# The joints of a two-block transformer kernel: first-half statistics and spread inside the next tiles, second-half work later, a fifth weight tile kept apart

**Profiler page.** How to read it: one execution, slowest core, us unless ns; L and a number is a source line. 1 busy time by engine, 2 the same in 40 slices (tenths; PEclk the granted TensorE clock), 3 DMA queues, 4 the chain that set the end, 5 groups by cost and what they waited for, 6 DMA issues and landing times.

```text
span 2578.9 us, 36129 instructions
## 1 busy us (share of the span) xinstructions
PE 2528.2 (98%) x13942; PEld 2126.1 (82%) x13942; DVE 1620.0 (63%) x2547; ACT 971.3 (38%) x1440; POOL 93.9 (4%) x181
## 2 busy tenths in 40 slices
PE   8999999999999999999999999999999999999997
PEld 6888888888888887669888888888888888888887
DVE  4877656754546557666655566775667877644447
ACT  6233533131312244764332243353222454533224
POOL 0000000000000000000000000000001000000000
PEclk9999999999999999999999999999999999999999
DMA  7332313433333321002545553224446322222232
GB/s 273 123 103 96 122 58 131 164 115 107 115 104 131 109 72 50 1 1 82 197 147 169 173 187 111 98 103 159 163 164 220 122 95 90 82 98 91 98 98 90
DMA packets 83963, 303.68 MB, mean 118 GB/s; under 512 B 9200, under 2 KB 11376, under 8 KB 83568
## 3 DMA queue, kind: packets, MB, share of 16 engines
q1 hardware_dynamic: 58336, 208.92, 23.6%
q0 software_dynamic: 25488, 92.81, 10.8%
HBM read 299.60 MB, written 2.10 MB: 117 GB/s over the span
## 4 chain that ended last, share of the span: by engine, by line
PE 92%; DVE 4%; ACT 2%; issue 1%; DMA 1%; POOL 0%; SPq 0%; POOLq 0%; DVEq 0%; ACTq 0%
PE G L552 20%; PE G L553 20%; PE G L554 20%; PE G L579 5%; PE G L580 5%; PE G L581 5%; PE B L1101 2%; PE G L646 1%; PE G L647 1%; PE G L648 1%; PE G L1063 1%; PE B L1077 1%; PE G L733 1%; PE G L735 1%; PE G L734 1%
## 5 line engine op out<-in xcount | busy, mean ns | idle before, releaser
L1218 ACT ACTIVATE Whi<-Wraw 128x1024 fp32r<-128x1024 f32 x341 | 358.1, 1051 | 420.6 <-DMA Wraw<-wstream_dram 409.2
L1817 DVE TENSOR_TENSOR Wlo<-Wraw,Whi 128x1024 fp32r<-128x1024 f32 x341 | 416.5, 1221 | 132.0 <-ACT Whi L1218 131.1
L552 PE MATMUL G<-h_hi,Whi 128*128 128x512 f32 (+1 forms) x1024 | 360.8, 352 | 2.1 <-DVE Wlo L1817 1.8
L553 PE MATMUL G<-h_lo,Whi 128*128 128x512 f32 (+1 forms) x1024 | 358.2, 350 | 0.0
L554 PE MATMUL G<-h_hi,Wlo 128*128 128x512 f32 (+1 forms) x1024 | 356.6, 348 | 0.0
L552 PE MATMUL G<-hs_hi,Whi 128*128 128x512 f32 x720 | 285.8, 397 | 4.0 <-DVE Wlo L1817 4.0
L553 PE MATMUL G<-hs_lo,Whi 128*128 128x512 f32 x720 | 281.6, 391 | 0.0
L554 PE MATMUL G<-hs_hi,Wlo 128*128 128x512 f32 x720 | 281.1, 390 | 0.0
L552 PE MATMUL G<-hid_hi,Whi 128*128 128x512 f32 (+1 forms) x760 | 278.3, 366 | 0.3 <-DVE X L2857 0.3
L553 PE MATMUL G<-hid_lo,Whi 128*128 128x512 f32 (+1 forms) x760 | 278.6, 367 | 0.0
L554 PE MATMUL G<-hid_hi,Wlo 128*128 128x512 f32 (+1 forms) x760 | 276.3, 364 | 0.0
(11 more groups left out here) (509 smaller groups left out, 4604.5 us busy)
## 6 DMA issues: line engine op xcount, KB each, us to landing
Wraw<-wstream_dram SPq DMA_DIRECT2D x341, 512.0 KB, 3.3
Araw<-adaw_dram POOLq DMA_DIRECT2D x176, 512.0 KB, 3.9
Eraw<-wstream_dram SPq DMA_DIRECT2D x16, 512.0 KB, 5.1
FIRST<-firstw_dram SPq DMA_DIRECT2D x6, 1024.0 KB, 18.9
X<-xin_dram SPq DMA_DIRECT2D x4, 768.0 KB, 6.9
X<-xin_dram SPq DMA_DIRECT2D x2, 1536.0 KB, 7.3
out_dram<-X SPq DMA_DIRECT2D x16, 128.0 KB, 1.7
ROW<-rows_dram SPq DMA_DIRECT2D x2, 768.0 KB, 6.7
```

The source lines that it names most:

```text
L552: pe.matmul(o, wh, hi[:, a:b], start=(k == 0), stop=False)
L553: pe.matmul(o, wh, lo[:, a:b], start=False, stop=False)
L1218: act.activation(hi, raw, ACT.Copy).then_inc(w_hi, 1)
L1817: dve.tensor_tensor(lo, raw, hi.bitcast(F32), ALU.subtract).then_inc(w_lo, 1)
```

**Starting point.**

| what | before |
|---|---|
| median of 3 runs | 2575.6 us (2571.78 to 2588.64) |
| profiled execution, its own time | 2580.6 us |
| span of the profile | 2578.9 us |
| PE busy | 2528.2 us (98%) |
| DVE busy | 1620.0 us (63%) |
| ACT busy | 971.3 us (38%) |
| granted TensorE clock, mean | 0.992 |
| joint 0, from 1180 to 1240 us | PE busy 58.80 us, clock 1.00 |
| joint 1, from 1655 to 1725 us | PE busy 66.59 us, clock 0.98 |
| joint 2, from 2030 to 2090 us | PE busy 54.30 us, clock 0.94 |
| joint 3, from 2170 to 2235 us | PE busy 61.79 us, clock 0.97 |

**Reference program.**

```python
# layer 1 of the first stack, after attention (joint 0)
x = x + mod_x[2] * y_x                                   # y_x = o @ att_w_out
x = x + mod_x[5] * sqrelu_mlp(rms_norm(x, norm2_g[layer]) * (1 + mod_x[4]) + mod_x[3],
                              mlp_w1[layer], mlp_w2[layer])

# second stack: a layer norm behind each residual (joints 1 to 4)
def _layernorm(x, g, b):
    xf = x.astype(jnp.float32)
    mu = jnp.mean(xf, axis=-1, keepdims=True)
    var = jnp.mean(jnp.square(xf - mu), axis=-1, keepdims=True)
    y = (xf - mu) * lax.rsqrt(var + LN_EPS)
    return (y * g.astype(jnp.float32) + b.astype(jnp.float32)).astype(x.dtype)
```

**Patch.** Seen from PE, the statistics of half 0 now stand inside the first tile of half 1 (after piece 4) instead of behind it, and its spread inside the second tile (after piece 4). The statistics of half 1 move from step 3 to step 6 of the staggered first half of `edge_start`, its spread from step 6 to step 10 of 13. DVE takes the residuals and sums of half 1 one step later, between the pieces of half 0, and its variance and reciprocal behind all eight pieces. The low split of the joint's last tile moves ahead of the last residual of half 0, and ACT's high split with it. In three joints the first tile after the joint gets slot 0 of the separate slots, is loaded once the first tile of the joint is done, and is split at the end of the joint. Some lines of the diff that only renumber loads and splits behind this are left out here.

```diff
--- before.py
+++ after.py
@@ -51,7 +51,8 @@
 
 
 JOINTS = (T_AOUT + 4, T_S + N_MIX + 4, T_S + N_S - 4, T_S + N_S + N_MIX + 4)
-APART = {t0 + j: (j, t0) for t0 in JOINTS for j in range(4)}
+EXITS = {t0 + 8: t0 + 1 for e, t0 in enumerate(JOINTS) if e != 2}
+APART = {t0 + j: (j, t0 - 3) for t0 in JOINTS for j in range(4)} | {t: (0, free) for t, free in EXITS.items()}
 AHEAD = {t0 + j for t0 in JOINTS for j in range(4, 8)}
 
 
@@ -416,7 +417,7 @@
         def w_after(t):
 
             if is_apart(t):
-                return At(APART[t.c][1] - 3)
+                return At(APART[t.c][1])
             return t + (-7 if t.i is None and t.c in AHEAD else -3)
 
         def unit(t):
@@ -464,7 +465,7 @@
 
             def load_joint(t0):
 
-                for t in range(t0, t0 + 8):
+                for t in range(t0, t0 + (9 if t0 + 8 in EXITS else 8)):
                     sp.wait_ge(w_hi, t - 3)
                     wait(sp, tile_done, w_after(At(t)))
                     sp.dma_start(w_of(At(t))[0], wstream[unit(t)]).then_inc(w_raw[t % 4], 16)
@@ -547,7 +548,10 @@
                 for a, b in parts(rng):
                     for k in range(kt):
                         hi, lo = src(k)
-                        wh, wl = Whi[:, s, k * P:(k + 1) * P], Wlo[:, s, k * P:(k + 1) * P]
+                        if is_apart(t):
+                            wh, wl = [w[:, k * P:(k + 1) * P] for w in w_of(t)[1:]]
+                        else:
+                            wh, wl = Whi[:, s, k * P:(k + 1) * P], Wlo[:, s, k * P:(k + 1) * P]
                         o = ps(G[t % 2], a, b)
                         pe.matmul(o, wh, hi[:, a:b], start=(k == 0), stop=False)
                         pe.matmul(o, wh, lo[:, a:b], start=False, stop=False)
@@ -689,19 +693,19 @@
                             wait(pe, tile_free[t % 2], t // 2)
                         for k in range(kt):
                             last = part_product(t, src, p, k, kt, k == 0, k == kt - 1)
+                            if p == 1 and j == 0 and k == 4:
+                                edge_stats(e, 0)
+                            if p == 1 and j == 1 and k == 4:
+                                edge_spread(e, 0)
                         last.then_inc((e_a_done, tile_done)[p], 1)
-                        if p == 1 and j == 0:
-                            edge_stats(e, 0)
-                        if p == 1 and j == 1:
-                            edge_spread(e, 0)
 
             def edge_start(e, t0, src, sset):
 
                 for p, lag in ((0, A_LAG), (1, B_LAG if e else B_LAG0)):
                     for n in range(KD + lag[3]):
-                        if p == 0 and n == 3:
+                        if p == 0 and n == 6:
                             edge_stats(e, 1)
-                        if p == 0 and n == 6:
+                        if p == 0 and n == KD + 2:
                             edge_spread(e, 1)
                         for u in range(4):
                             k = n - lag[u]
@@ -1405,13 +1409,14 @@
                 if e < 4:
                     split_hi(At(t0 + 6))
                 square_a(1)
+                if e < 4:
+                    split_hi(At(t0 + 7))
                 square_a(2)
                 square_a(3)
+                std(0)
                 square_b(0)
-                std(0)
-                if e < 4:
-                    split_hi(At(t0 + 7))
-                square_b(1)
+                if e == 4:
+                    square_b(1)
                 if e == 4:
                     upper(0, 0)
                     upper(0, 1)
@@ -1428,17 +1433,20 @@
                     return
                 upper(0, 0)
                 upper(0, 1)
-                square_b(2)
+                square_b(1)
                 upper(0, 2)
                 upper(0, 3)
-                square_b(3)
+                square_b(2)
                 upper(0, 4)
                 upper(0, 5)
-                std(1)
+                square_b(3)
                 upper(0, 6)
                 upper(0, 7)
+                std(1)
                 for k in range(KD):
                     upper(1, k)
+                if t0 + 8 in EXITS:
+                    split_hi(At(t0 + 8))
 
             def rms_upper(p, k):
 
@@ -2115,18 +2123,18 @@
                 middle(5)
                 residual(2, 0)
                 add(0, 5)
+                if e < 4:
+                    split_lo(At(t0 + 7))
                 residual(3, 0)
                 add(0, 6)
                 add(0, 7)
+                variance(0)
                 residual(0, 1)
+                invert(0)
                 add(1, 4)
-                variance(0)
-                invert(0)
-                if e < 4:
-                    split_lo(At(t0 + 7))
-                residual(1, 1)
-                add(1, 5)
                 if e == 4:
+                    residual(1, 1)
+                    add(1, 5)
                     dve.wait_ge(e_spread, 2 * e + 1)
                     shift(0, 0)
                     shift(0, 1)
@@ -2150,31 +2158,35 @@
                 shift(0, 0)
                 shift(0, 1)
                 lower(0, 0)
+                residual(1, 1)
                 shift(0, 2)
                 lower(0, 1)
-                residual(2, 1)
-                add(1, 6)
+                add(1, 5)
                 shift(0, 3)
                 lower(0, 2)
-                residual(3, 1)
-                add(1, 7)
+                residual(2, 1)
                 shift(0, 4)
                 lower(0, 3)
+                add(1, 6)
                 shift(0, 5)
                 lower(0, 4)
-                variance(1)
+                residual(3, 1)
                 shift(0, 6)
                 lower(0, 5)
-                invert(1)
+                add(1, 7)
                 shift(0, 7)
                 lower(0, 6)
                 lower(0, 7)
+                variance(1)
+                invert(1)
                 dve.wait_ge(e_spread, 2 * e + 2)
                 shift(1, 0)
                 for k in range(1, KD):
                     shift(1, k)
                     lower(1, k - 1)
                 lower(1, KD - 1)
+                if t0 + 8 in EXITS:
+                    split_lo(At(t0 + 8))
 
             def rms_shift(p, k):
...
```

More of the change, by code:

```diff
@@ L494, in _ @@
             load_joint(T_AOUT + 4)
-            stream(T_AOUT + 12, T_S)
+            stream(T_AOUT + 13, T_S)
             for l in range(2):
@@ L506, in _ @@
                 if l == 0:
-                    stream(t0 + N_MIX + 12, t0 + N_S - 4)
+                    stream(t0 + N_MIX + 13, t0 + N_S - 4)
                     load_joint(t0 + N_S - 4)
                 else:
-                    stream(t0 + N_MIX + 12, t0 + N_S)
+                    stream(t0 + N_MIX + 13, t0 + N_S)
             for p in range(2):
@@ L1337, in chunk @@
                         g = e_tile(t, j) if group else ps(G[t % 2], a0, b0)
-                        evac(t, split=not (c0 == 0 and j < (1 if rng == FULL else 2)))
+                        evac(t, split=not (c0 == 0 and j < (1 if rng == FULL else 3)))
                         act.activation(T[:, j % 2, a0:b0], g, ACT.Relu).then_inc(tile_free[t % 2], 1)
@@ L1784, in _ @@
                         fn = NF * l + 8 * c0 + j
-                        evac(t, split=c0 > 0 or j > 0)
+                        evac(t, split=c0 > 0 or j > 1)
                         g = e_tile(t, 2 * j) if c0 == 0 and j < 2 else ps(G[t % 2], NC, NT)
@@ L2011, in chunk @@
                         hn = At(h0_ + CH * c0 + j, i, CH)
-                        if c0 > 0 or j >= (1 if rng == FULL else 2):
+                        if c0 > 0 or j >= (1 if rng == FULL else 3):
                             split_lo(t + 2)
@@ L2734, in _ @@
                 for t in range(N_MIX):
-                    if l == 0 or t > 1:
+                    if l == 0 or t > 2:
                         split_lo(At(t0 + t + 2))
+                    elif t == 1:
+                        split_lo(At(t0 + 4))
                     if t == 0:
@@ L2814, in _ @@
                         fn = NF * l + 8 * c0 + j
-                        if c0 > 0 or j > 0:
+                        if c0 > 0 or j > 1:
                             split_lo(t + 2)
```

**After the run.** Change in run time: +0.28%.

The changed kernel took 2587.49 us (median of 20 runs, 2580.47 to 2594.03), the kernel before 2580.69 us in the same comparison (median of 20 runs, 2571.78 to 2588.64). The ratio is 1.0028, with a 95% interval of 1.0019 to 1.0038: slower by 7.2 us (2580.69 x 0.0028), of which the interval leaves 4.9 to 9.8 us.

What follows compares the result with a forecast made beforehand. PE bounds the kernel, its order of work against DVE's setting its idle time at the joints. Joints and end cost 12 us, PE's clock 2 us: 2575.6 + 14 = 2589.6 us; predicted 2589 us, range 2574 to 2602 us.

Steps and rivals of the forecast that it cites:

- The main cause: Joints: half 1's spread at step 10 comes late on PE, which starves about 0.5 us at each of eight pieces.
- joint 1: Joint 1, read in detail and carried to the other joints: net loss of 2.5 us.
- joint 3: Joint 3: the same net loss as at joint 1, 2.5 us.
- end of the kernel: End of the kernel: 0 to 1 us gained.
- clock, all joints: PE's clock, which fell to 0.94 in the joint that idled most: 2 us added to the loss.
- How soon half 0 is done: Joint 1: half 0 is made about 1 us sooner, putting half 1's spread at 1693.9 us.
- the statistics of half 0: Joint 1: 1.06 us earlier on PE, they meet a sum not yet ready; PE gains a wait of about 1 us.
- Joints 0 and 2: Joints 0 and 2: some 4 us lost, through faster consumption of half 1 or a sum already late.
- The slot apart: Behind joint 1: removes the 1.10 us wait; about 0.7 us of that is left once the bank must be free.
- The rival: Half 0 and behind joints: low parts come sooner, PE's waits go, starvation is shorter, for 2568 us; no separate chance given.

**Why the prediction was right in direction and twice too large.**

The forecast was 2589 us, 14 us more than before; the kernel came out 7.2 us slower. That the time itself, 2587.49 us, lies so near 2589 us is luck: the forecast started from 2575.6 us, and the kernel before took 2580.69 us in the comparison.

**The main cause was named and holds.** The forecast said that the spread of half 1, put at step 10 of the staggered first half, stands too late on PE, so that DVE and ACT, which need 10.7 us for the eight pieces of half 1, deliver them late and PE starves. In the changed kernel the scale was ready at 1691.06 us in joint 1, and DVE stood 4.08 us for PE's spread. The first two tiles of half 1, 5.7 us of matmuls without a gap before, took 9.6 us; the forecast had counted 4 us of starvation (0.5 us at each of eight pieces). With the spread alone moved from step 10 to step 8 the changed kernel's ratio to the kernel before fell from 1.0028 to 0.9993, 9.0 us. With the same spread alone moved from step 6 to step 10 in the kernel before, it took 2589.17 us against 2574.12 us, 15.4 us more.

The Trainium skill, TensorE: Matmul & The Clock Gate, section "Step-by-step: what each phase is for", says that matmuls stay in program order and only weight loads are pulled ahead. The trace agrees: PE stood 0.28 us at 1700.03 us for a later piece while the third and fourth tile, behind it in the program, had the earlier pieces ready.

Stretch by stretch, each beginning with its joint, the forecast and the two profiled executions compare as follows. The last column is half of the time that PE was busy at half clock, after less before:

| stretch, us | forecast | measured | of which clock |
|---|---|---|---|
| joint 0 | +4 | +1.7 | 0 |
| joint 1 | +2.5 | +2.5 | 0 |
| joint 2 | +4 | +1.9 | -1.6 |
| joint 3 | +2.5 | +0.1 | -1.7 |
| end of the kernel | -1 to 0 | +1.1 | 0 |
| clock, all joints | +2 | in the rows above | -3.3 in all |

Without the clock the measured rows add up to 10.6 us, against 12 us in the forecast.

**The term that was mis-sized: the clock.** The forecast added 2 us for a lower clock of PE. The clock went the other way. In the kernel before, PE stood 1.11, 0.58 and 0.27 us in half 0 of joint 1, and 3.4 us at half clock began at 1686.2 us, during which a 128x256 matmul started every 0.21 us and not every 0.12 us; that costs some 1.6 us. Joint 3 did the same after waits of 1.10, 0.58 and 0.28 us, and joint 2 had 6.8 us at half clock. In the changed kernel joint 3 has none, joint 2 has 3.4 us, and the 3.4 us of joint 1 come only behind its eight tiles. The gain of 3.3 us in place of a loss of 2 us is most of the 6.8 us by which the forecast was too large. It is no accident of the profiled execution: the mean granted clock was 0.9937 over the 20 runs of the changed kernel and 0.9921 over 27 runs of the kernel before, which is worth about 4 us in 2580 us (an estimate that takes PE as busy throughout).

Which part of the change raises the clock is narrowed by the other runs, but none has it alone. Three kernels keep the residuals of half 1 in their old places: the kernel before, at a mean of 0.9921, the same with the late spread, at 0.9916 (5 runs), and the same with the part behind the joints, at 0.9915 (11 runs). Three have them in the new places: the changed kernel, at 0.9937, the same with the spread two steps earlier, at 0.9936 (11 runs), and the same with the statistics of half 0 put back, at 0.9943 (11 runs). So it is neither the late spread nor the slot apart nor the early statistics of half 0. What remains is that DVE takes the residuals and sums of half 1 later, with the statistics of half 1 later on PE.

**How soon half 0 is done.** The forecast counted 1 us gained there. Taken back by the 2.1 us that joint 1 began later (1657.6 against 1655.5 us), PE reached half 1 at 1694.8 us; the forecast had 1696.6 us for it, and the kernel before some 1697.6 us. Of the nearly 3 us, 1.2 us are shorter waits: those for a piece of half 0 were 0.34 and 0.19 us where they had been 1.11 and 0.27 us, the wait of 0.58 us for the statistics of half 1 is gone, and the statistics of half 0 made PE wait 0.27 us, where the forecast had 1 us. The rest is the half clock that does not fall there. The spread of half 1 came at 1692.0 us by the same clock, not 1693.9 us, and the last low part at 1703.7 us, not 1705.6 us: 2 us late and not 4 us. The first two tiles of half 1 ended 1.2 us later than before, not 3 us.

**Joint 1 is right partly by luck.** Its total came to the 2.5 us forecast because the stretch lost behind the tiles what it had gained ahead of them: the half clock came there after all, from 1720.6 us, and PE waited 1.76 us for the second tile behind the joint, where it had waited 1.10 and 0.27 us in all, while the forecast had a gain of 0.7 us. Joint 3 does the same work and lost only 0.1 us; there the half clock stayed away and so did the wait of 1.17 us behind the joint.

**Joints 0 and 2.** The forecast put 4 us on each; the stretches that begin with them grew by 1.7 and 1.9 us. Late spread alone, without the sooner half 0, does cost 3.7 and 4.1 us there. At joint 0, where the clock was full in both kernels, the waits in half 0, 1.2 us in the kernel before, are gone, so that the growth of 1.7 us leaves some 2.9 us for the starvation. At joint 2 it is 3.5 us without the clock, near the forecast: half 0's sum comes even later there (PE waited 3.31 us for it, against 1.82 us before), and against that the wait of 1.48 us for the first tile behind the joint goes.

**The slot apart.** The forecast gave it about 0.7 us at a joint. The whole part behind the joints gave 3.6 us when tried alone (2570.29 against 2574.12 us, ratio 0.9986). In its trace 1.9 us of that lie between joint 2 and joint 3, where no slot is added but a split comes one tile sooner. Behind joint 1 the wait partly moves on to the second tile, which waited 1.17 us when this part stood alone and 1.76 us in the changed kernel.

**The end of the kernel.** 0 to 1 us gained was forecast, 1.1 us was lost. With half 0's statistics and spread put back behind their tiles the stretch took 35.5 us as before, so it is that move which costs there: PE stops for the sum with the last of the tile's six pieces still undone, and stood 2.41 us for it, against 1.55 us in the kernel before.

**The rival.** The forecast's way to 2568 us was that waits vanish in half 0 and behind the joints. In part they do: half 0 waits 1.2 us less in each of joints 0, 1 and 3, though not in joint 2, and the part behind the joints gives 3.6 us alone. This is too little to outweigh a spread that costs 15.4 us when moved alone.

**What to carry to other kernels.**

Where one engine must issue a small step (here a broadcast of 128 by 128 matmuls) that another engine's chain of work hangs on, place it by the chain: count from the step to the use of the chain's last piece, and compare that with the time the chain needs. Here it needs 10.7 us. Between the step and the first piece of half 1 PE had 6.7 us of other matmuls before and 1.8 us after, and it takes another 5 us for the first seven pieces of half 1. That makes 11.7 us before, which is enough, and 6.8 us after, short by 3.9 us, as much as the two tiles were drawn out. Look also at when its input is ready: DVE idle for 4.08 us with the scale in hand says that the step may move up, and a move of six pieces gave back 9.0 us over four joints. When work is taken out of the way of one half and piled on the other, count what the first half gains too: here 1.2 us of waits at a joint, and the fall of the clock that had followed these waits.

**What the runs showed of the hardware.**

Short regular gaps left PE's clock alone; the falls came after longer ones, though not after every one. The view by windows of the kernel before, with the granted clock as the third number from the end:

```profile
1686.20:1689.60 3.40, 3.40 (x17) 3.30 (x16) 2.56 (x9) 2.59 (x6) 0.00 (x0) 0.50 0.00 0
2061.70:2068.50 6.80, 6.64 (x31) 6.64 (x32) 5.66 (x20) 4.67 (x9) 0.00 (x0) 0.50 0.00 0
2194.80:2198.20 3.40, 3.40 (x16) 3.40 (x17) 2.89 (x12) 2.59 (x7) 0.00 (x0) 0.50 0.00 0
```

The changed kernel:

```profile
1720.60:1724.00 3.40, 3.40 (x10) 2.63 (x9) 2.72 (x3) 2.53 (x4) 0.00 (x0) 0.50 0.04 17
2055.10:2058.50 3.40, 3.40 (x17) 3.40 (x17) 2.04 (x9) 0.71 (x2) 0.00 (x0) 0.50 0.00 0
```

In these stretches PE ran at half clock (1.2 GHz) with work to do: 13.6 us in and right behind the joints of the kernel before, 6.8 us in those of the changed one. In the 4.3 us ahead of the fall at 2061.70 us PE had stood 0.44 and 1.80 us, and it was in a wait of 0.58 us as the clock fell; before the fall at 2055.10 us it had stood once for 3.31 us. Where PE starved in joint 1 of the changed kernel, 9.6 us with PE busy 7.49 us, one gap of 0.88 us and then gaps of up to 0.28 us, the clock stayed at 1.00 (2.4 GHz). A wait of 1.76 us at 1719.79 us was followed by the fall at 1720.60 us; in the changed kernel with the spread two steps earlier the same wait took 1.78 us, and no fall followed:

```profile
1715.86 0.50 PE L556 MATMUL G<-hs_hi,Whi 128*128 128x512 f32 x1 [1.78 <-DVE Wlo L1825]
```

```profile
1715.00:1725.00 10.00, 9.14 (x40) 7.52 (x41) 7.33 (x10) 4.35 (x6) 0.53 (x1) 1.00 0.43 146
```

So the length of one gap does not by itself tell whether the clock falls here. The Trainium skill, TensorE: Matmul & The Clock Gate, section "What's actually happening", has two levels, half and full, set by how busy the engine has been; the trace agrees on the levels, with 0.50 and 1.00 in these rows.
